# Reordering the opening, the output projections and the modulation loads of a two-layer streaming trunk

## The diff under test

1. *Opening.* x is loaded tile by tile, each with its semaphore, ahead of all modulation weights; masks, lambda and the sub-norm go behind the weights. The first modulation groups become four quarters that hold 256 shift and 256 scale columns each (two transfers of 1 MB with rows of 1 KB), so that one quarter serves k = 2q and 2q + 1. The norm runs per tile on arrival. Only quarter 0, its second step and three groups of transposes stand before chunk A0; the other quarters and transposes stand at listed steps inside it. The lambda arithmetic's end (the exp and three small operations) moves to the start of the second attention.
2. *Side modulation.* The 24 batches (two groups' pieces of one slot) are one 1-MB transfer each, in two alternating buffers, issued two slots ahead of use and behind the weight load of that time; they are used in slots 2 to 23, two of them in slots 12 and 18. Every batch still sums into bank 5.
3. *Output projections.* In chunks 7 and 15 the last four k run tile by tile instead of the last two. A tile's square, gate, root, reciprocal and one update over all 1024 columns on DVE follow at once, and in layer a its norm for layer b too, interleaved with the next tile; POOL's adds and ACT's scaling are gone. Three groups of transposes instead of five stand before chunk 8, the rest beside its k = 1 to 5; DVE's order there is written out.
4. *Unread matmuls.* `keep_warm` multiplies the identity by itself into a bank that is overwritten later: 14, 5, 8 and 7 times in the opening, 24, 10 and 12 times at the seam.

The core of the diff:

```diff
-            sp.dma_start(first[0], i["mod_w_a"][0].rearrange("(k p) n -> p k n", p=P)[:, :, 0:NC]).then_inc(s_first[0], 16)
-            sp.dma_start(x[:, 0:NT, :], i["x_prompt"].rearrange("b (t p) n -> p (b t) n", p=P)).then_inc(s_x, 16)
-            sp.dma_start(x[:, NT, :], i["x_sample"].rearrange("s q n -> (s q) n")).then_inc(s_x, 16)
-            sp.dma_start(maskf, i["masks"]).then_inc(s_mask, 16)
+            x_rows = i["x_prompt"].rearrange("b (t p) n -> p (b t) n", p=P)
+            for t in range(TT):
+                sp.dma_start(x[:, t, :], x_rows[:, t, :] if t < NT else i["x_sample"].rearrange("s q n -> (s q) n"))\
+                    .then_inc(s_x[t], 16)
             sp.dma_start(lnT[:, :, :], i["lnT"]).then_inc(s_vec, 16)
             sp.dma_start(biasT[:, :, :], i["biasT"]).then_inc(s_vec, 16)
-            sp.dma_start(lamv, i["lam"].partition_broadcast(P)).then_inc(s_vec, 16)
-            sp.dma_start(subs[:, :], i["subln_b"].rearrange("a (n b) -> (a n) b", b=1)).then_inc(s_vec, 16)
-
-            def load_first(n):
-
-                cols = slice(NC * order[n], NC * (order[n] + 1))
-                sp.dma_start(first[n], i["mod_w_a"][0].rearrange("(k p) n -> p k n", p=P)[:, :, cols]).then_inc(s_first[n], 16)
+
+            def load_first(q):
+
+                for a in range(2):
+                    cols = slice(D * a + 2 * P * q, D * a + 2 * P * (q + 1))
+                    sp.dma_start(first[q][:, :, 2 * P * a:2 * P * (a + 1)],
+                                 i["mod_w_a"][0].rearrange("(k p) n -> p k n", p=P)[:, :, cols]).then_inc(s_first[q], 16)
 
             def load(n):
                 ci, s = divmod(n, SL)
@@ -473,26 +494,42 @@
                 sp.dma_start(wraw[n % 2].rearrange("p (k n) -> p k n", k=2), piece(chunks[ci][1], chunks[ci][2], s))\
                     .then_inc(s_w[n % 2], 16)
 
-            load_first(1)
-            load(0)
-            load(1)
-            load_first(2)
-            load_first(3)
-            sp.wait_ge(s_xhA, len(NORM_ACT))
-            sp.wait_ge(s_xh, len(NORM_DVE))
+            def load_batch(m):
+
+                ci, s = divmod(m, SL)
+                if m >= 2:
+                    sp.wait_ge(s_mu, m - 1)
+                if m == 1:
+                    sp.wait_ge(s_macc, 2)
+                if m == 13:
+                    sp.wait_ge(s_mdone, task_end[5])
+                _, w, c = mods[order[4 + 2 * ci]]
+                sp.dma_start(batch_buffer(m), w.rearrange("(k p) n -> p k n", p=P)[:, 2 * s:2 * s + 2, NC * c:NC * (c + 2)])\
+                    .then_inc(s_mw[m % 2], 16)
+
+            for q in range(4):
+                if q == 3:
+                    sp.wait_ge(s_macc, 1)
+                load_first(q)
+                if q < 3:
+                    load(q)
+            sp.dma_start(maskf, i["masks"]).then_inc(s_mask, 16)
+            sp.dma_start(lamv, i["lam"].partition_broadcast(P)).then_inc(s_lam_in, 16)
+            sp.dma_start(subs[:, :], i["subln_b"].rearrange("a (n b) -> (a n) b", b=1)).then_inc(s_lam_in, 16)
+            load_batch(0)
+            load(3)
+            load_batch(1)
+            sp.wait_ge(s_xh0, TT)
...
+            for n in range(2, SL * YA):
+                if n + 2 < SL * YA:
                     load(n + 2)
+                for kk in range(2):
+                    m = batch_at.get((n + 1, kk), 0)
+                    if m > 1:
+                        load_batch(m)
...
+            def y_end(layer):
+
+                for t in range(TT):
+                    y_square((YA, YB)[layer] + 1, t)
+                    if layer == 0 and t:
+                        act.wait_ge(s_x2, t)
+                        x_square(1, xh2, t - 1)
+                    y_root(layer, t)
+                    if layer == 0 and t:
+                        x_root(TT + t - 1, TT + t, TT + t)
+                        if t - 1 in NORM_ACT:
+                            x_normed(xh2, t - 1)
+                if layer == 0:
+                    act.wait_ge(s_x2, TT)
+                    x_square(1, xh2, NT)
+                    x_root(TT + NT, 2 * TT, 2 * TT)
+                    w_high(SL * B0)
...
+            def y_end(layer):
+
+                for t in range(TT):
+                    y_gated((YA, YB)[layer] + 1, t)
+                    if layer == 0 and t:
+                        variance(TT + t - 1)
+                    dve.wait_ge(s_ysr, layer * TT + t + 1)
+                    nc.vector.reciprocal(yvar[:, 0, t:t + 1], yvar[:, 2, t:t + 1]).then_inc(s_yr, 1)
+                    if layer == 0 and t:
+                        inverse_root(TT + t - 1)
+                    dve.wait_ge(s_yr, layer * TT + t + 1)
+                    dve.wait_ge(s_xr, 32 + 16 * layer)
+                    dve.wait_ge(s_pjV, freed[(YA, YB)[layer] + 1, t][1][1])
+                    nc.vector.scalar_tensor_tensor(x[:, t, :], ysb[:, t, :], yvar[:, 0, t:t + 1], x[:, t, :],
+                                                   ALU.mult, ALU.add).then_inc(s_x2, 1)
+                    if layer == 0 and t - 1 in NORM_DVE:
+                        dve.wait_ge(s_x2, t)
+                        normed(1, xh2, t - 1, s_xh)
+                if layer == 0:
+                    dve.wait_ge(s_x2, TT)
+                    variance(TT + NT)
+                    inverse_root(TT + NT)
+                    normed(1, xh2, NT, s_xh)
...
+            samples_kv(1)
+            w_low(SL * B0)
+            h_low("kv", 0)
+            both(0)
+            both(1)
+            h_low("kv", 1)
+            both(2)
+            w_low(SL * B0 + 1)
+            both(3)
+            h_low("kv", 2)
+            both(4)
+            h_low("kv", 3)
+            samples_kv(5)
+            both(5)
+            for idx in range(6, 10):
+                both(idx)
+                h_low("kv", idx - 2)
+                if idx == 6:
+                    w_low(SL * B0 + 2)
...
+        start_steps = {(1, 0): [("first", 1)], (1, 2): [("second", 1)], (1, 3): [("turn", 4)],
+                       (2, 2): [("first", 2)], (3, 1): [("second", 2)], (3, 3): [("turn", 7)],
+                       (4, 0): [("first", 3)], (4, 3): [("second", 3)], (5, 2): [("turn", 10)]}
...
+            def keep_warm(bank, n):
+
+                for _ in range(n):
+                    mm(bank[:, 0:P], ident, ident, start=True, stop=True)
...
-                    steps[-2 * TT:] = [(k, t) for t in range(TT) for k in (KT - 2, KT - 1)]
+                    last_k = 4 if ci in (YA + 1, YB + 1) else 2
+                    steps[-last_k * TT:] = [(k, t) for t in range(TT) for k in range(KT - last_k, KT)]
...
+            pe.wait_ge(s_x[NT - 1], 16)
+            keep_warm(ps[0], 14)
+            turn("xa", 0)
+            turn("xa", 1)
+            keep_warm(ps[0], 5)
             first_mod(0)
             second(0)
-            first_mod(1)
-            turn("xa", 0)
-            turn("xa", 1)
-            second(1)
+            keep_warm(ps[0], 8)
             turn("xa", 2)
-            turn("xa", 3)
+            keep_warm(ps[0], 7)
             for ci in range(A0, YA):
                 project(ci, "xa")
...
-            for idx in range(5):
-                turn("xb", idx)
+            keep_warm(ps[7], 24)
+            turn("xb", 0)
+            keep_warm(ps[7], 10)
+            turn("xb", 1)
+            turn("xb", 2)
+            keep_warm(ps[0], 12)
```

More of the change, by code:

```diff
@@ L135, in build @@
         wraw = [sub(WR, 4 * b, 2 * NC) for b in range(2)]
-        mraw = [cut(WR, 8 + 4 * b, k=2, n=NC) for b in range(2)]
         G = [sb(f"gate_{l}", [P, 2, D]) for l in "ab"]
@@ L739, in read @@
[L739 to L747 removed]
+                        if e == "act":
+                            act.wait_ge(s_pj, TT * ci + t + 1)
@@ L947, in pair_b @@
                 read_g(1, p, 1)
+            nc.scalar.activation(small[:, 2:4], small[:, 0:2], ACT.Exp).then_inc(s_lamx, 1)
             g_high(1, 0, 0)
@@ L1043, in _, with variance, inverse_root, normed @@
             nc.vector.memset(cT[:, :, ROWS:32], 0.0).then_inc(s_cz, 1)
[L1045 to L1055 removed]
+            def variance(a):
+                dve.wait_ge(s_ss, a + 1)
+                nc.vector.tensor_scalar(ss[:, a:a + 1], ss[:, a:a + 1], 1.0 / D, EPS, ALU.mult, ALU.add).then_inc(s_var, 1)
+            def inverse_root(a):
+                dve.wait_ge(s_sqrt, a + 1)
+                nc.vector.reciprocal(rstd[:, a:a + 1], ss[:, a:a + 1]).then_inc(s_rstd, 1)
+            def normed(stage, dst, t, done):
+                a = TT * stage + t
+                dve.wait_ge(s_rstd, a + 1)
+                nc.vector.tensor_scalar(dst[:, t, :], x[:, t, :], rstd[:, a:a + 1], None, ALU.mult).then_inc(done, 1)
             def read_partial(m):
@@ L1343, in _, with both @@
             h_low("ya", KT - 1)
-            stream(YA, B0, split=2, ahead=1)
-            residual(0, NT)
-            norm(1, xh2)
-            for idx, (n, (kind, k)) in enumerate(tr_of["xb"]):
-                if idx == 5:
-                    w_low(SL * B0 + 1)
```

(4 more changed lines are left out.)

415 lines of the change are left out of this document (195 added, 220 removed).

## What the kernel has to compute

```python
shift, scale, gate = split(silu(c) @ mod_w_a + mod_b_a, 3)
h = rmsnorm(x, ln_pre_a) * (1 + scale) + shift
q, k, v, g = split(h @ w_in_a, 4)
o = stick_breaking_attention(q, k_all, v_all)            # layer a
x = x + gate * rmsnorm((o * silu(g)) @ w_out_a, ln_post_a)
kv_shift, kv_scale = split(silu(c) @ mod_w_kv + mod_b_kv, 2)
kb, vb = split((rmsnorm(x, ln_kv) * (1 + kv_scale) + kv_shift) @ w_kv_b, 2)
# layer b: the same frame, differential attention over kb, vb
# (two softmaxes, the second times lambda = exp(..) - exp(..) + const, subtracted)
```

## Where the time went without the edit

| | |
|---|---|
| median of three timed runs | 973.96 us (973.44 to 974.03) |
| the profiled execution | 969.76 us |
| its span, first to last instruction | 967.9 us |
| PE busy in the span | 890.8 us (92%) |
| PE weight loads, beside the matmuls | 677.6 us (70%) |
| DVE, ACT, POOL busy | 469.5, 411.0, 36.0 us |
| mean granted clock of PE | 0.972 |

### One profiled run, no edit

One profiled execution on the slowest core, in us unless ns is written; L12 is line 12 of the kernel. 1 busy time (PEld: TensorE's weight loads), 2 busy tenths in 40 slices (PEclk: granted clock), 3 DMA queues, 4 the chain that ended last, 5 costly groups with the idle time before them and its releaser, 6 DMA issues.

```text
span 967.9 us, 15062 instructions
## 1 busy us (share of the span) xinstructions
PE 890.8 (92%) x5704; PEld 677.6 (70%) x5704; DVE 469.5 (49%) x844; ACT 411.0 (42%) x889; POOL 36.0 (4%) x73
## 2 busy tenths in 40 slices
PE   2899999999989999999894999999989999898995
PEld 1576666767757777765783788888867888775884
DVE  0542323212167777466635824243356566467824
ACT  3422112202156667466536622242246666556523
POOL 0000000000000000020002000000000000110002
PEclk9899999989989999999898999999999999998998
DMA  9945664565431121388224122524221021386522
GB/s 338 345 138 190 215 219 153 173 246 189 161 101 44 29 81 41 109 302 323 97 67 152 41 90 69 193 77 163 67 86 45 22 91 44 122 293 235 189 76 109
DMA packets 74033, 138.55 MB, mean 143 GB/s; under 512 B 4848, under 2 KB 22512, under 8 KB 73840
## 3 DMA queue, kind: packets, MB, share of 16 engines
q1 hardware_dynamic: 71280, 127.15, 38.5%
q0 software_dynamic: 2688, 10.49, 2.8%
HBM read 121.37 MB, written 16.25 MB: 142 GB/s over the span
## 4 chain that ended last, share of the span: by engine, by line
PE 84%; DMA 4%; issue 3%; ACT 3%; SPq 3%; DVE 3%; POOL 0%; DVEq 0%; ACTq 0%
PE bank L1507 19%; PE bank L1509 18%; PE bank L1508 18%; PE bank L1566 3%; PE bank L1548 2%; PE bank L1670 2%; PE bank L1817 2%; PE bank L1681 2%; PE bank L1689 2%; PE bank L1833 2%; PE bank L1723 2%; DMA arena<-in_mod_w_a 2%; PE bank L1785 1%; PE bank L1521 1%; PE bank L1744 1%
## 5 line engine op out<-in xcount | busy, mean ns | idle before, releaser
L1507 PE MATMUL bank<-w_parts,h_parts 128*128 128x512 f32 x640 | 258.0, 403 | 7.3 <-DVE h_parts L1104 3.7
L1509 PE MATMUL bank<-w_parts,h_parts 128*128 128x512 f32 x640 | 251.7, 393 | 0.0
L1508 PE MATMUL bank<-w_parts,h_parts 128*128 128x512 f32 x640 | 251.7, 393 | 0.0
L714 ACT ACTIVATE w_parts<-arena 128x1024 fp32r<-128x1024 f32 x64 | 67.4, 1054 | 212.2 <-PE bank L1509 198.1
L1507 PEld LDWEIGHTS bank<-w_parts,h_parts 128*128 128x128 f32 x640 | 121.8, 190 | 44.6 <-issue 14.1
L1098 DVE TENSOR_TENSOR w_parts<-arena,w_parts 128x1024 fp32r<-128x1024 f32 x64 | 78.3, 1223 | 130.5 <-ACT w_parts L714 130.0
L1509 PEld LDWEIGHTS bank<-w_parts,h_parts 128*128 128x128 f32 x640 | 121.6, 190 | 26.5
L1508 PEld LDWEIGHTS bank<-w_parts,h_parts 128*128 128x128 f32 x640 | 122.0, 191 | 23.7
L1507 PE MATMUL bank<-h_parts,w_parts 128*128 128x320 f32 x256 | 89.4, 349 | 1.5 <-ACT arena L804 0.8
L1509 PE MATMUL bank<-h_parts,w_parts 128*128 128x320 f32 x256 | 79.1, 309 | 0.0
L1508 PE MATMUL bank<-h_parts,w_parts 128*128 128x320 f32 x256 | 78.9, 308 | 0.0
(11 more groups left out here) (157 smaller groups left out, 1173.3 us busy)
## 6 DMA issues: line engine op xcount, KB each, us to landing
arena<-in_w_in_a SPq DMA_DIRECT2D x32, 512.0 KB, 5.8
arena<-in_mod_w_b SPq DMA_DIRECT2D x24, 512.0 KB, 4.5
arena<-in_mod_w_a SPq DMA_DIRECT2D x4, 2048.0 KB, 15.5
arena<-in_mod_w_kv SPq DMA_DIRECT2D x16, 512.0 KB, 5.2
arena<-in_cache_a_k SPq DMA_DIRECT2D x16, 512.0 KB, 5.7
arena<-in_cache_a_v SPq DMA_DIRECT2D x16, 512.0 KB, 4.8
arena<-in_w_kv_b SPq DMA_DIRECT2D x16, 512.0 KB, 3.8
arena<-in_w_in_b SPq DMA_DIRECT2D x16, 512.0 KB, 3.9
```

The lines of the kernel that those rows point to most:

```text
L714: nc.scalar.activation(whl[:, n % 2, 0, :], wraw[n % 2], ACT.Copy).then_inc(s_whi, 1)
L1507: mm(out, ah, wh, start=start, stop=False)
L1508: mm(out, ah, wl, start=False, stop=False)
L1509: return mm(out, al, wh, start=False, stop=stop)
```

## Measured

Run time went down by 1.6%.

The changed kernel takes 958.41 us (957.72 to 959.66), the kernel before 973.75 beside it: a ratio of 0.9844 (0.9827 to 0.9861), 15.3 us less. A second set on another occasion gave 956.62 against 972.53, 0.9836 (0.9820 to 0.9851). The forecast was 956.3, in a range of 946 to 968.

The account below looks back on a forecast made before the run. PE bounds the kernel, holding 84% of the 967.9 us span, so gains come only from its waits. Terms −7.7 − 5.0 + 0.3 − 2.8 + 0.3 − 2.8 = −17.7 off the 973.96 median gave 956.3 us, range 946 to 968.

Parts of the forecast that it names:

- Opening: Start through chunk A0: first projection matmul 10.6 us earlier, less added work in A0; net −7.7 us (−10 to −2).
- two h-chain waits: In A0, at k = 2 and k = 4: affine, high and low chains outlast the matmuls beside them, +1.1 us.
- the landing of x[3]: Opening: the fourth x tile arrives at 10.1 us, in the same 2,450 KB that land at 10.04 today.
- The guess for 1-KB rows: Opening: 1-KB rows move slower than 2-KB ones, so the first modulation quarter lands at 17.7, not 16.8.
- The slower rival (977): Opening and seam: unread matmuls don't raise the clock and cost more than they give, 977 us; chance 0.07.
- Chunk 4 and the last tasks: Earlier batches remove PE's modulation-weight wait and low clock in chunk 4, −5.0; last modulation task nearer chunk 5's end, +0.3.
- Seam: From the last y matmul into chunk 8: tile-by-tile order shortens the wait for the norm, −2.8 us (0 to −6).
- The forecast of k = 0 (6.0 earlier): Seam: chunk 8's first projection step starts at 533.4 instead of 539.4.
- the 1.1-us wait for slot 3: Before tile 0's k = 6 in chunks 7 and 15: PE waits for slot 3's weight split, +1.1 us each.
- the wait at k = 4 (1.75): Chunk 8: DVE's affines and splits take some 1.75 us longer than PE's matmuls, so k = 4 starts at 551.0.
- Attention b: Its start: three small DVE operations and a table load moved before a weight split, +0.3 us (0 to 0.65).
- Tail: Last matmul to last store: 3.1 us instead of 7.0, with 1.1 given back, −2.8 us (−1.5 to −4).

Follow-up runs that it names:

- the kernel with the later batches: Changed kernel with every side-modulation batch from the third on issued in the slot that uses it, one transfer and two buffers kept: 957.98 us, 0.9856.
- the load first: Kernel before with one line moved, SP issuing a slot's weight load ahead of the modulation-buffer wait and its two pieces: 971.63 us, timed once.
- At the old lead: Changed kernel with each side-modulation batch issued only when PE has used the one before, as in the kernel before: 958.16 us, timed once.

## Afterwards

### Why the prediction held, point by point

**Opening (−7.7; measured −6.1 to −7.0).** Behind the opening the changed kernel is 8.3 to 9.0 ahead, at 4.1 it is 8.1 to 8.7, 2.0 of that put off. The chain was right step by step: from the landing of the quarter to the first projection matmul 7.9 us were worked out and 7.7 measured; two h-chain waits in chunk 0 were priced 1.1 and measured 1.46. The term that was mis-sized is the landing of x[3], 11.0 instead of 10.1, and with it that of the quarter, 18.4 instead of 17.7. The guess for 1-KB rows was right: 2.7 MB in the 7.6 us from 10.1 to 17.7 are 355 GB/s, and 353 to 362 were measured. (The upper end for the landing, 19.1, is 18.9 by its own terms.) The late x[3] is no work of the change, as a second profile of the kernel before and the kernel with the later batches, whose opening is the changed kernel's, show:

```profile
10.98 3.64 PE L1535 MATMUL bank<-arena 128*32 128x512 f32 x16 [10.98 <-DMA arena<-in_mod_w_a]
```

```profile
10.24 5.96 PE L1587 MATMUL bank<-const 128*128 128x128 f32 x28 [10.24 <-DMA arena<-in_x_prompt]
...
25.57 0.48 PE L1592 MATMUL bank<-w_parts,h_parts 128*128 128x512 f32 x1
```

The first 2 MB of the kernel before came at 10.04 in one execution and 10.98 in the other; where x[3] came at 10.24, the first projection matmul stands at 25.57, the forecast being 25.6. The Trainium skill, "DMA: Bandwidth & Descriptors", Specifications, gives 512 bytes as the smallest transfer at line rate. Read as the length of a row, the runs disagree with it: 401 GB/s, 353 to 362 and 297 to 300 at 2 KB, 1 KB and 512 bytes.

**Unread matmuls.** That they hold the clock up is shown: 4.3 us in the opening, 3.1 at the seam without them. The slower rival (977) was wrong, as they ran low only in the beginning and ended ahead of the data they wait beside. That eight of the first fourteen would be low had no row behind it: the fourteen took 5.31 us where 5.3 was taken, and 4.70 to 6.29 over all profiles that have them.

**Chunk 4 and the last tasks (−4.7; measured −5.5 against the first profile, −2.2 against the second).** The figures are the leads at 5.3 less those at 4.1, where one batch and one task, 2.0 in all, are still put off. The mechanism held, the size was one execution's: three profiles with the old transfers and lead (the third with the load first) waited 1.8, 1.6 and 2.2 us and lost 3.2, 0 and some 1.6 more to the clock. The reason, the lead, holds as far as it was tried: a batch that stood beside the store for 11.7 us made no wait with 12.3 us of lead. At the old lead two waits of 0.5 us stayed; that they were not longer goes to the batch's form or to its moment behind the store, and the runs don't tell these apart.

**Seam (−2.8; measured −0.55 and −0.75).** The forecast of k = 0 (6.0 earlier) came out at 6.1, the 1.1-us wait for slot 3 at 1.11, the wait at k = 4 (1.75) at 1.77. The step that failed is where I stopped: I followed DVE's list to slot 2's split and took the rest as covered. Slot 3's split stands behind the h splits of k = 6 and 7 in both lists, and PE waits 1.51 for it. That is 1.5 of the 2.2 us missed here; the remaining 0.7 was not taken apart. With both splits moved ahead the seam gives 3.3 more.

**Attention b (+0.3; measured +0.45 with the low stretch in both kernels, +1.0 with it in neither).** From 13.3 to 15.3 the first profile of the changed kernel took 4.7 us more than the first one of the kernel before. 1.6 of it is the low stretch at 708, which that profile of before lacked and its second one has; some 2.1 more, against the second one, come near the end, with a 1.6-us wait for cached keys and a low stretch at 865 that the second profile of the changed kernel doesn't have. The change touches neither place. Over the ten profiles with the changed kernel's attention b, 13.3 to 15.3 takes 248.3 to 253.0 us, 249.9 in the middle, and in three of the old one 247.6, 248.4 and 249.3: the first profile of the changed kernel is the longest of all, and about 1.5 us lie between the middles.

**Tail (−2.8; measured −2.5).** 3.0 us from the last matmul to the last store where 3.1 was worked out, the update at 1.28 where 1.25 was taken, the wait at 1.11.

**The sum.** Against its own base, the profiled execution, the forecast was 7.7 us too good: 2.2 from the seam, 0.8 from the opening and chunk 4 together, 0.3 from the tail, 4.4 from attention b. The median moved by 15.3, not by 10.0, because the timed executions of the kernel before (968.4 to 974.6 over all sets) mostly lie above its two profiled ones (969.76 and 967.82), and those of the changed kernel don't. So the number was right partly because two misses cancelled. Where the timed executions of the kernel before spend those 3 to 5 us is open, as only profiled ones have rows. The mean granted clock, which is on record for these executions, fits a part of it: it is 0.972 and 0.975 in the two mild profiles, below 0.972 in 22 of 24 timed executions, 0.9645 in the middle, and 0.961 in the profile with the load moved, which took 971.63. The time follows it only loosely (968.39 us at 0.974, but 970.12 at 0.965 and 973.56 at 0.969), so something else varies too. That a kernel with fewer waits has fewer places where the clock can fall is argued, not shown.

### What to carry to other kernels

When a chain of waits is removed, follow each engine's written list to its end, not to the first new wait: here the next late instruction but one cost half of what the stage was to give, and moving four calls brought it back. Compare two forms of a transfer only at the same moment against the traffic beside them. A wait that the profile shows once has a price of its own and a price in the clock behind it, and the second may or may not fall due; take two profiles before such a term goes into a sum. Unread matmuls paid where the work behind the wait is PE's own (2.8 to 4.3 us a place), and next to nothing, 0.6 us at most, where another engine is busy all the way through.

### What the runs showed of the hardware

The granted clock fell behind the same short waits in one execution and not in another: after 1.6 and 1.8 us in chunk 4 it stayed at 1.00 and fell to 0.50, and behind waits of 0.5, 1.4 and 0.7 us at the start of attention b it fell in ten of fourteen profiles. Rows of 512 bytes, 1 KB and 2 KB moved 297 to 300, 353 to 362 and 401 GB/s at full share. Beside the store of av the second of two transfers of 512 KB, issued with it, landed in 9.1 to 9.7 us; one transfer of 1 MB landed in 11.7 us when issued 1.3 us behind the store, in 7.3 when issued 6.6 us behind it, and in 5.0 when issued 2.7 us ahead of it. The first 2 MB of x or of modulation weights of an execution landed at 9.97 to 11.20 us.
